# Three groups of small matmuls each issued in two parts, with dense matmuls between the parts

### Which function is being tuned?

```python
# scores of the queries against 31 compressed keys, 8 heads
s_c = jnp.einsum('bhgtd,bhcd->bhgtc', qc, k_cmp).astype(jnp.float32) + head_bias(d_c)
...
# mLSTM: sum over the keys of each query's weights, and the mean square of the head's output
den = jnp.sum(s, axis=-1) + a * jnp.einsum('bhtd,bhd->bht', qc, n)
...
hm = hm * lax.rsqrt(jnp.mean(hm * hm, axis=-1, keepdims=True) + NORM_EPS)
...
# norm behind the mixer, then the cross attention
y = hybrid_mixer(h, ...)
x = x + rms_norm(y, mix_norm_post[l])
h = rms_norm(x, xattn_norm_pre[l])
y = memory_cross_attention(h, rms_norm(mem, mem_norm[l]), w_xq[l], w_xkv[l], w_xo[l])
```

### What was edited?

The scores of the first two query blocks stay behind unit 18; those of the last two go inside unit 19, behind half of its matmuls. The mLSTM's second column sums move into the middle of the first four chunks of the first output unit, and the squares stay behind those chunks. The mixer's sums move into the middle of the cross attention's second key unit, and its row behind that unit; both stood behind the first.

```diff
-            def cmp_scores():
+            def cmp_scores(blocks):
                 pe.wait_ge(cmp_out, 1)
                 pe.wait_ge(v_stored, 2)
-                for qb in range(TB):
+                for qb in blocks:
                     for c in range(4):
                         for half in range(2):
...
-                last.then_inc(k_qk, 1)
+                if qb == TB - 1:
+                    last.then_inc(k_qk, 1)
...
-                         within=(lambda: nsa_scores(0)) if n == 13 else None)
+                         within={13: lambda: nsa_scores(0), 19: lambda: cmp_scores((2, 3))}.get(n))
...
                 elif n == 18:
-                    cmp_scores()
+                    cmp_scores(range(2))
                     gates_turn()
...
                 for k in range(4):
                     out_parts(j, k)
+                    if j == 0 and k == 1:
+                        ml_denominators(1)
                 if j == 0:
-                    ml_denominators(1)
                     ml_squares(1)
...
-            def mix_factor():
+            def mix_sums():
 
                 pe.wait_ge(summed, SUM0["post_mix"] + 9)
                 pe.wait_ge(r_done, 1)
...
                 last.then_inc(stat_done, 1)
+
+            def mix_factor():
+
                 pe.wait_ge(mix_r_made, 1)
...
-                    unit(U0["xkv"] // 4 + it, j, bank[j], range(KC), m_hi, m_lo, True, True, MEM, made=R0["mem"] if u == 0 else None)
-                if u == 0:
+                    unit(U0["xkv"] // 4 + it, j, bank[j], range(KC), m_hi, m_lo, True, True, MEM, made=R0["mem"] if u == 0 else None,
+                         within=mix_sums if u == 1 else None)
+                if u == 1:
                     mix_factor()
```

### What did one profiled run look like?

How to read it: one execution, slowest core, us unless ns; L and a number is a source line. 1 busy time by engine, 2 the same in 40 slices (tenths; PEclk the granted TensorE clock), 3 DMA queues, 4 the chain that set the end, 5 groups by cost and what they waited for, 6 DMA issues and landing times.

```text
span 2807.8 us, 56305 instructions
## 1 busy us (share of the span) xinstructions
PE 2763.1 (98%) x23448; PEld 2635.9 (94%) x23448; DVE 1452.4 (52%) x1921; ACT 1078.5 (38%) x1583; POOL 246.2 (9%) x210
## 2 busy tenths in 40 slices
PE   7999999999999999999999999999999999999998
PEld 7976998999999999997699999999999986999998
DVE  6686753644426444348764443435444367644433
ACT  4465524432224232346653222214443246423222
POOL 2010201000000000018610000000000000100000
PEclk9999999999999999999999999999999999999999
DMA  5320331222332323331122323343233332222332
GB/s 203 107 76 16 116 110 46 91 97 97 98 98 80 101 96 94 95 98 55 44 76 90 101 91 96 98 154 106 90 100 90 103 132 87 68 98 95 97 96 72
DMA packets 76185, 263.96 MB, mean 94 GB/s; under 512 B 8388, under 2 KB 10564, under 8 KB 75776
## 3 DMA queue, kind: packets, MB, share of 16 engines
q1 hardware_dynamic: 69408, 248.93, 27.8%
q10 hardware_dynamic: 5632, 8.39, 0.8%
q0 software_dynamic: 992, 4.42, 0.4%
HBM read 253.29 MB, written 8.42 MB: 93 GB/s over the span
## 4 chain that ended last, share of the span: by engine, by line
PE 95%; DVE 2%; ACT 2%; issue 1%; DMA 0%; SPq 0%; DVEq 0%; ACTq 0%
PE bank L516 82%; PE bank L1156 2%; PE bank L569 2%; PE bank L634 1%; PE bank L1296 1%; PE bank L791 1%; PE bank L1316 1%; PE bank L900 1%; PE bank L1109 0%; PE bank L916 0%; PE bank L1328 0%; DVE w_lo L1879 0%; PE bank L950 0%; PE bank L1089 0%; ACT w_hi L1373 0%
## 5 line engine op out<-in xcount | busy, mean ns | idle before, releaser
L516 PE MATMUL bank<-h_hi,w_hi 128*128 128x256 f32 x4720 | 930.8, 279 | 0.7 <-DVE w_lo L1879 0.7
L516 PE MATMUL bank<-h_hi,w_lo 128*128 128x256 f32 x4720 | 922.5, 277 | 0.0
L516 PE MATMUL bank<-h_lo,w_hi 128*128 128x256 f32 x4720 | 922.0, 277 | 0.0
L1879 DVE TENSOR_TENSOR w_lo<-w_raw,w_hi 128x1024 fp32r<-128x1024 f32 x468 | 577.5, 1237 | 367.9 <-ACT w_hi L1373 194.3
L516 PEld LDWEIGHTS bank<-h_hi,w_hi 128*128 128x128 f32 x4720 | 714.5, 188 | 11.3 <-issue 8.1
L516 PEld LDWEIGHTS bank<-h_hi,w_lo 128*128 128x128 f32 x4720 | 713.8, 188 | 0.0
L516 PEld LDWEIGHTS bank<-h_lo,w_hi 128*128 128x128 f32 x4720 | 713.1, 188 | 0.0
L1373 ACT ACTIVATE w_hi<-w_raw 128x1024 fp32r<-128x1024 f32 x468 | 477.4, 1051 | 230.0 <-PE bank L516 161.3
L1899 DVE TENSOR_TENSOR t<-bank,rB 128x512 f32<-128x512 f32 x260 | 179.2, 691 | 506.5 <-PE bank L516 503.6
L516 PE MATMUL bank<-a_hi,w_hi 128*128 128x256 f32 x1672 | 325.6, 276 | 0.0
L516 PE MATMUL bank<-a_hi,w_lo 128*128 128x256 f32 x1672 | 325.6, 276 | 0.0
(11 more groups left out here) (337 smaller groups left out, 2614.3 us busy)
## 6 DMA issues: line engine op xcount, KB each, us to landing
w_raw<-in_w_gu SPq DMA_DIRECT2D x220, 512.0 KB, 3.3
w_raw<-in_w_dn SPq DMA_DIRECT2D x80, 512.0 KB, 3.7
w_raw<-in_w_dn SPq DMA_DIRECT2D x40, 384.0 KB, 3.1
w_raw<-in_w_pw SPq DMA_DIRECT2D x24, 512.0 KB, 3.3
w_raw<-in_w_in SPq DMA_DIRECT2D x22, 512.0 KB, 4.3
w_raw<-in_w_xkv SPq DMA_DIRECT2D x16, 512.0 KB, 3.3
w_raw<-in_w_kv SPq DMA_DIRECT2D x16, 512.0 KB, 3.3
stick_qkv<-t ACTq DMA_DIRECT2D x24, 256.0 KB, 2.0
```

Of the source, the lines that this page charges most:

```text
L516: last = nc.tensor.matmul(dst[:, c:c + HALF], w, o[:, at + c:at + c + HALF], start=start and c == 0, stop=stop, skip_group_check=True)
L1879: V.tensor_tensor(cut(w_lo, slot, UNIT), cut(w_raw, slot, UNIT), cut(w_hi, slot, UNIT).bitcast(f32), sub).then_inc(w_lo_made, 1)
```

### How long did it take before?

| what | value |
|---|---|
| time, median of 3 runs | 2815.67 us (2812.75 to 2816.37) |
| the profiled execution's own time | 2809.59 us |
| its span | 2807.8 us |
| TensorE busy | 2763.1 us (98%) |
| VectorE, ScalarE, GpSimd busy | 52%, 38%, 9% |
| mean granted clock of TensorE | 0.994 |
| column sums and squares of the second head pair (L964, L971) | from 268.46 us to 271.96 us |
| dense matmuls of 256 columns in the last 1.4 us before the scores | 14, at a granted clock of 1.00 |

### What happened to the run time?

The edit hardly moved the run time (-0.18%).

The changed kernel takes 2810.64 us (median of 20 executions, 2802.32 to 2813.93), the kernel before 2814.94 us (median of 20, 2808.89 to 2818.83). The ratio is 0.9982 with a 95% interval of 0.9976 to 0.9988: a gain of 3.4 to 6.8 us, centred on 5.1 us (0.0018 of 2815). That is faster by a margin that the executions resolve, and within 0.2%.

The account below looks back on a forecast made before the run. TensorE, busy for 98% of the span, was taken to bound the kernel. Clock 2.2 us plus mixer 1.5 us minus breaks 0.3 us gave a 3.4 us gain: 2812.2 us, range 2808.5 to 2816.

Parts of the forecast that it names:

- The bound: In the three changed places, TensorE's own order of work alone decides when the next dense matmul starts; busy 98% of the span.
- The two dips: Low clock after the scores costs about 2.3 us, after the second column sums and squares about 1.5; half to two thirds saved.
- The fear that the gate transposes: Behind the first half of the scores the gate transposes still follow, a reservation about its harmless length; no separate size given.
- The mixer: At the mixer's norm, sums wait 0.88 us and the row 0.62 us; dense matmuls now cover each, saving some 1.5 us.
- The breaks: The two extra breaks in TensorE's order of work cost 0.1 to 0.2 us each.
- VectorE's slack: At the mixer's norm VectorE gets the row about 1 us later, but has slack until the sums of the next norm.
- The way to slower: Both score halves lower the clock and the later row holds VectorE up: near 2819 us; slower by over 0.2% 0.03.

### Why was the prediction right, and where a term was not?

The measured outcome, 4.3 us between the medians and 5.1 us by the ratio, has two causes. TensorE no longer stands idle at the mixer's norm, which is 1.50 us. And in more executions it keeps its full clock of 2.4 GHz at three places: the mean granted clock rose from 0.9925 to 0.9937, an estimated 3.3 us.

**The bound.** The prediction took TensorE's own order of work to decide the time at all three places. That held: with nothing removed from the work, the way from the first score to the end of unit 19 became 2.6 us shorter, that from the first output unit to the mLSTM's factors 1.6 us, that from the memory's feature sum to the query stage 1.9 us, in one pair of traces.

**The two dips, foretold at about 2.2 us of 3.8.** The sum was near and the picture behind it was not. The prediction read both dips of the trace of before, the one behind the scores and the one behind the second column sums, as standing costs of every execution, of which splitting would save a part. In fact splitting saves them all and they are not always there. In 16 repeats within one execution the clock fell behind 11 of the whole score runs and 12 of the whole sum runs, to 1.2 GHz where the fall fills a window, and behind none of the 64 halves. In the kernel's own places, with scores and sums whole, it fell behind the scores in two of four traces and behind the sums in three of four; two of these four traces had the repeats just ahead. Splitting was worth 0.85 us for each repeat of the scores and 1.58 us for each of the sums, 2.4 us together; the two splits alone, with the mixer left as it was, measured 2.0 us (ratio 0.9993, 0.9984 to 1.0001). That the forecast of 2.2 us lies so near is luck: a dip that is there costs more than was read from its stretch (the two ways became 2.6 and 1.6 us shorter, against 2.3 and 1.5 us), and in part of the executions there is none. The prediction also took 4.53 us for the length of the score run. The granted clock from 113.3 to 118 us was 0.81, so the dip had begun inside it; at full clock the run takes 3.76 us and a half 1.97 us. The fear that the gate transposes behind the first half of the scores would still bring the clock down came true in neither trace of a kernel with the split.

**The mixer, foretold at 1.5 us, was the mis-sized term.** The idle 0.88 and 0.62 us are gone as foretold, but the stretch is 1.9 us shorter at full clock (78.70 to 76.82 us), since busy time fell too (76.84 to 76.46 us). The prediction also had no clock in this term. With sums and row in one piece, the wait for GpSimd, the four sums, the wait for the reciprocal and the row make a sparse stretch of their own, and in three of five traces with that order the clock fell there too: the stretch then took 80.24 and 80.31 us in two of them, 1.5 to 1.6 us more. In both traces with it split the clock stayed up. By these few traces the split is worth an estimated 1.9 us and three fifths of 1.5 us, 2.8 us; the split of the mixer alone measured 2.8 us (ratio 0.9990, 0.9981 to 0.9998).

**The breaks, at 0.1 to 0.2 us each, and VectorE's slack.** The breaks were as small as foretold: where the clock held, a repeat in halves took 0.23 us more than a whole one with the scores and 0.33 us less with the sums. The row reaches VectorE 0.8 us later, counted from the first matmul behind the memory's feature sum (28.60 us before, 29.44 us after), and TensorE waits for nothing more on its account: up to the query stage its idle time is 0.36 us, where it was 1.86 us.

**The whole.** Two splits 2.0 us and mixer 2.8 us make 4.8 us, against 5.1 us measured and 3.4 us foretold; each of the two has an interval nearly 5 us wide, so it proves little that they add up. The way to slower, both halves of the scores bringing the clock down, did not occur.

The Trainium skill's page "TensorE: Matmul & The Clock Gate", section "Part 1: The HAM clock gate", says that in three measured kernels the gate passed either half or all of the clock's pulses and nothing between. Every dip here reads 0.50 where it fills a window, and the trace agrees. The same section says that the monitor runs freely and does not start anew with a kernel, so that the point at which the clock turns differs from run to run. The same scores, followed by half clock in some repeats and by full clock in others, agree with that. Its section "HAM oscillation — how this bites in real kernels" tells of a clock that falls while TensorE waits for data. Here it fell with no waiting: over 16 repeats of two units and the whole scores, TensorE is listed as busy for 249.00 of 249.00 us, at a mean clock of 0.92.

### What carries over to other kernels?

A run of matmuls with one or a few dozen columns can bring TensorE's clock down though the engine is listed as busy throughout: here 23 of 32 runs of 3.5 to 3.8 us did. None of 64 halves did, with 1.5 us or more of dense matmuls between them and no matmul added. A dip seen in one trace is a chance and not a fixed cost: count it over many repeats before you book it, and compare medians of many executions, since one pair of profiles can have the wrong sign (2807.8 us before, 2808.7 us after). Sums whose result passes through another engine and comes back are best issued with dense work ahead of and behind them: here that hid 1.5 us of waiting, and the clock, which had fallen there in three of five traces, stayed up in both traces with it.
